# Attention heads issued one per gate unit instead of two per second gate unit

**Trace summary.** The page is one execution under the profiler, slowest core; times in us unless marked ns, Lnnn a source line. Parts: engine busy times, 40 slices in busy tenths (PEclk is TensorE's granted clock), DMA queues, the critical chain, the costliest instruction groups (busy, mean ns, idle before and its releaser), DMA issues.

```text
span 1162.0 us, 23578 instructions
## 1 busy us (share of the span) xinstructions
PE 962.2 (83%) x10387; PEld 849.6 (73%) x10387; DVE 525.0 (45%) x859; ACT 359.8 (31%) x541; POOL 46.3 (4%) x43
## 2 busy tenths in 40 slices
PE   5999999889999998999998867767676767676764
PEld 5999999889999987899887866646454545554542
DVE  4546667666565556778875641212020212111112
ACT  4445546453333335343754411010010000001011
POOL 0100001300000000000210200000000000000000
PEclk8999999999999998999999879988898888888887
DMA  9755423736555553455436777999999999999993
GB/s 332 237 170 171 137 73 91 254 130 206 190 180 181 180 182 109 146 156 170 128 128 229 267 301 304 393 420 422 419 422 421 422 422 422 423 423 424 422 421 142
DMA packets 121377, 310.02 MB, mean 267 GB/s; under 512 B 5637, under 2 KB 92361, under 8 KB 113001
## 3 DMA queue, kind: packets, MB, share of 16 engines
q1 hardware_dynamic: 119568, 304.66, 69.9%
q0 software_dynamic: 1008, 4.20, 1.0%
q10 hardware_dynamic: 744, 0.35, 0.1%
HBM read 308.14 MB, written 1.05 MB: 266 GB/s over the span
## 4 chain that ended last, share of the span: by engine, by line
PE 51%; issue 42%; DVE 3%; DMA 2%; ACT 1%; POOL 1%; SPq 0%; ACTq 0%; POOLq 0%; DVEq 0%
PE ps L672 16%; PE ps L674 15%; PE ps L673 15%; DMA arena<-in_w_proj_b 1%; PE ps L927 1%; DVE w_lo L1322 1%; PE ps L838 1%; PE ps L770 0%; PE ps L826 0%; DMA rows<-in_g_mix 0%; PE ps L816 0%; PE ps L805 0%; PE ps L804 0%; DVE h L1412 0%; DVE gates L1488 0%
## 5 line engine op out<-in xcount | busy, mean ns | idle before, releaser
L672 PE MATMUL ps<-x_hi,w_hi 128*128 128x256 f32 x928 | 267.4, 288 | 0.0
L673 PE MATMUL ps<-x_lo,w_hi 128*128 128x256 f32 x928 | 263.4, 284 | 0.0
L674 PE MATMUL ps<-x_hi,w_lo 128*128 128x256 f32 x928 | 263.3, 284 | 0.0
L1322 DVE TENSOR_TENSOR w_lo<-arena,w_hi 128x2048 fp32r<-128x2048 f32 (+3 forms) x83 | 165.5, 1997 | 65.0 <-ACT w_hi L1064 64.3
L999 PE MATMUL ps<-arena,xg 128*32 128x128 f32 x3968 | 137.2, 300 | 62.9 <-DMA arena<-in_w 55.6
L672 PEld LDWEIGHTS ps<-x_hi,w_hi 128*128 128x128 f32 x928 | 178.1, 192 | 5.4 <-issue 4.3
L999 PEld LDWEIGHTS ps<-arena,xg 128*32 128x32 f32 x3968 | 122.8, 121 | 79.7 <-DMA arena<-in_w 66.9
L673 PEld LDWEIGHTS ps<-x_lo,w_hi 128*128 128x128 f32 x928 | 178.1, 192 | 1.6 <-issue 1.0
L674 PEld LDWEIGHTS ps<-x_hi,w_lo 128*128 128x128 f32 x928 | 178.0, 192 | 0.2
L1064 ACT ACTIVATE w_hi<-arena 128x2048 fp32r<-128x2048 f32 (+3 forms) x83 | 138.5, 1671 | 48.9 <-PE ps L674 26.5
L1782 DVE TENSOR_TENSOR hid<-silu_e,ps 128x128 f32<-128x128 f32 x32 | 9.2, 288 | 188.5 <-ACT silu_e L1285 188.5
(11 more groups left out here) (274 smaller groups left out, 1330.3 us busy)
## 6 DMA issues: line engine op xcount, KB each, us to landing
arena<-in_w SPq DMA_DIRECT2D x93, 2048.0 KB, 24.0
arena<-in_w_in SPq DMA_DIRECT2D x43, 1024.0 KB, 5.3
arena<-in_w_ffn_in SPq DMA_DIRECT2D x22, 1024.0 KB, 5.1
arena<-in_w_ffn_out SPq DMA_DIRECT2D x11, 1024.0 KB, 4.9
arena<-in_w_out SPq DMA_DIRECT2D x8, 1024.0 KB, 6.1
third_w<-in_w SPq DMA_DIRECT2D x3, 2048.0 KB, 12.6
arena<-in_w_mem_kv SPq DMA_DIRECT2D x2, 1024.0 KB, 5.7
arena<-in_w_pool_o SPq DMA_DIRECT2D x4, 512.0 KB, 3.4
```

The costliest lines, as they stand in the source:

```text
L672: mm(dst, l_hi, r_hi, start=start, stop=False)
L673: mm(dst, l_hi, r_lo, start=False, stop=False)
L674: return mm(dst, l_lo, r_hi, start=False, stop=stop)
L1322: v.tensor_tensor(w_lo[:, u % 3, 0:n], ring[:, u % 3, 0:n], w_hi[:, u % 3, 0:n].bitcast(F32), ALU.subtract).then_inc(lo_ready, 1)
```

**Starting point.**

| | before |
|---|---|
| median of 3 runs | 1163.87 us (1162.25 to 1163.96) |
| the profiled execution | 1163.87 us, span 1162.0 us |
| TensorE busy over the span | 962.2 us (83%) |
| VectorE busy over the span | 525.0 us (45%) |
| ScalarE busy over the span | 359.8 us (31%) |
| TensorE busy from 100 to 180 us | 80.0 us of 80.0 us, granted clock 1.00 |
| VectorE busy from 100 to 180 us | 50.9 us |
| ScalarE busy from 100 to 180 us | 44.3 us |

**Reference program.**

```python
def stick_breaking_attention(q, k, v):
...
        z = jnp.einsum('bhqd,bhkd->bhqk', q_blk, kf) * scale
...
        log1m = jnp.where(mask, jax.nn.log_sigmoid(-z), 0.0)
        excl = lax.cumsum(log1m, axis=3, reverse=True) - log1m
        a = jnp.where(mask, jnp.exp(jax.nn.log_sigmoid(z) + excl), 0.0)
        return jnp.einsum('bhqk,bhkd->bhqd', a, vf)
...
    scores = jnp.einsum('bshd,bmhd->bhsm', q.astype(jnp.float32), mk.astype(jnp.float32))
    p = jax.nn.softmax(scores / float(np.sqrt(X_HEAD_DIM)), axis=-1)
    out = jnp.einsum('bhsm,bmhd->bshd', p, mv.astype(jnp.float32))
...
        merged = (gates[:, :, 0] * y_pool.astype(jnp.float32)
                  + gates[:, :, 1] * y_sb.astype(jnp.float32)
                  + gates[:, :, 2] * y_x.astype(jnp.float32)).astype(h.dtype)
```

**Change tried.** Before, every second gate unit is followed by one step with the scores of two heads, the middle of the two heads before them and the values of the pair before those. Now every gate unit k is followed by a step with the scores of head k and the middle of head k - 1; at odd k it has the values of heads k - 3 and k - 2 too. After the first unit of the branch outputs only the middle of head 11 is left, where the middles of heads 10 and 11 and the values of 8 and 9 stood; the values of 10 and 11 stay after the second. The waits of TensorE for its inputs follow: the queries of the cross-attention are waited for before head 0, the pool mixer's output before the step of head 1, the memory values before head 8. The heads of the second layer stay as they were.

```diff
     for k in range(12):
         unit(first["gate"] + k)
-        if k % 2:
-            plan.append(("heads", *([x, x + 1] if x >= 0 else [] for x in (k - 1, k - 3, k - 5))))
+        plan.append(("heads", [k], [k - 1] if k else [], [k - 3, k - 2] if k > 2 and k % 2 else []))
     plan.append(("sigmoid", 0, [(0, j) for j in range(4)]))
     start = first["merge"]
     for n in range(12):
         unit(start + n)
         if n == 0:
-            plan.append(("heads", [], [10, 11], [8, 9]))
+            plan.append(("heads", [], [11], []))
         elif n == 1:
             plan.append(("heads", [], [], [10, 11]))
...
-                if 0 in s_:
+                if s_ == [0]:
                     wait_out(pe, first["xq"])
+                if s_ == [1]:
                     pe.wait_ge(pool_out, 1)
-                if 8 in s_:
+                if s_ == [8]:
                     wait_out(pe, first["mv"])
```

**Predicted.** TensorE was taken to bound the stretch where the change acts; restarts of +1.2 us and a shorter end wait of -0.4 us gave +0.8 us on 1163.87 us, so 1164.6 us, 8 times in 10 between 1161.8 and 1167.8 us.

**After the run.** The edit cost 0.6% of the run time.

| | before | after |
|---|---|---|
| median | 1163.73 us (1162.25 to 1163.96, 5 runs) | 1169.18 us (1168.04 to 1173.95, 5 runs) |
| ratio of the times | | 1.006, interval 1.0043 to 1.0078 |
| span of the profiled execution | 1162.0 us | 1168.5 us |
| first gate unit evacuated | 94.20 us | 95.58 us |
| first finished sum of the branches cast | 199.66 us | 206.95 us |

The account below looks back on a forecast made before the run.

Parts of the forecast that it names:

- The change removes no matmul: On TensorE's path among the gate units: no matmul goes away, and only six more restarts add time, +1.2 us.
- Each of the six added steps costs a restart of 0.2 us: Twelve heads steps instead of six among the gates: six more restarts, 6 x 0.2 = +1.2 us on TensorE's path.
- The shorter lag from the scores to the middle: Lag of one gate unit instead of two: weights still ready before TensorE's middle, about 1 us in hand, no added time.
- 6.0 us estimated: Time from a unit's end to the finished weights of one head, with one exponential instead of two.
- 7.3 us were reckoned: TensorE's time until the next middle: 0.88 + 0.43 + 0.2 + 5.76 us, the 5.76 being a gate unit without heads.
- The way to a slower time that was named beside the forecast: Slack missing at eight stick-breaking heads, 0.4 us wait each, with restarts about 1168 us; slower by over 0.2% had 0.22.
- At the end, where the last middles wait for their weights: Only head 11 is left behind a short unit: about 0.3 us of wait instead of 0.7 us, -0.4 us.

**Why the prediction was wrong.**

The kernel was forecast at 1164.6 us, no measurable change, and 1167.8 us as the upper bound; it took 1169.18 us, a ratio of 1.006 (1.0043 to 1.0078), slower. The reasoning went through four steps. (A heads step is what TensorE does for the heads between two units; a middle is a head's product between its scores and its values, on all 128 rows.)

- **The change removes no matmul, so that TensorE's added cost is the extra restarts alone; the scores of one head were put at half of a pair's time.** This is the step that failed, and it is the main cause of the outcome. A restart is the 0.2 us by which the first matmul of a unit behind the heads is late. The matmuls are the same in number and in duration (428 ns), but before, the scores of an even and an odd head ran at the same time, on rows 0 to 63 and 64 to 127 of TensorE. A pair took 0.86 us and a single head takes 0.85 us; for cross-attention 1.07 us and 1.06 us. With every head in a step of its own, twelve single heads cost 8 x 0.85 + 4 x 1.06 = 11.0 us where six pairs cost 4 x 0.86 + 2 x 1.07 = 5.6 us: +5.5 us. The forecast halved 0.86 us to 0.43 us for one head. That the overlap is the cause, three runs show: with only a middle on all 128 rows put between the two heads' scores, in five of the six pairs and with plan and steps as before, the kernel lost 4.3 us (2.8 to 5.9); with the heads left neighbours but both on the same 64 rows (the odd heads then repeat the even heads' scores, in matmuls of the same number and shape) it lost 3.7 us (1.3 to 6.1); with a heads step at nearly every unit but the scores in pairs it lost nothing (-1.6 us, -3.6 to +0.2).
- **Each of the six added steps costs a restart of 0.2 us, together 1.2 us.** The size held for this kernel: the unit's first matmul took 0.31 or 0.32 us in the chain of waits instead of 0.12 us behind the steps with scores. That every heads step has this price was wrong. In the kernel with some middles in steps without scores, the unit went on at 0.12 us behind such a middle, and took 0.31 us behind the scores on 64 rows. The price comes with going back from 64 rows to 128, and the change has twelve such returns for six.
- **The shorter lag from the scores to the middle leaves about 1 us of slack.** This was right: no middle of a stick-breaking head waited. The weights were done 6.1 us behind the unit's end (6.0 us estimated). With a middle and one head's scores between them, two units' ends lay 7.67 us apart where 7.3 us were reckoned, since the scores of one head cost 0.85 us and not 0.43 us; so part of the slack of 1.1 to 2.4 us came from the very loss that was missed, and part from the values that some steps have ahead of the middle. The way to a slower time that was named beside the forecast, waits of 0.4 us at each of eight heads, did not happen; the kernel became slower in another way.
- **At the end, where the last middles wait for their weights, 0.3 us of wait are left of 0.7 us.** This was right: 0.2 us were left.

The sum with the mended term: 5.5 + 1.2 - 0.5 = +6.2 us. The stretch from the first gate unit to the first finished sum took 111.37 us instead of 105.46 us, +5.9 us, and the timed runs say +5 to +9 us. Behind the stretch little came back: the rest of the profiled execution took 961.6 us instead of 962.3 us.

The overlap could be read before the change was made. The group of the first score matmul showed sixteen instructions of 428 ns in 2.8 us of busy time, where 16 x 0.428 = 6.8 us laid end to end; and the chain of waits had the wider score matmuls of both heads as one piece of four instructions in 0.64 us, where a middle's two instructions of the same width took 0.43 us. Part of the first gap is plain pipelining: the same sixteen cover 5.6 us when no head overlaps another.

The Trainium skill, page "TensorE: Matmul & The Clock Gate", Part 3 on packing small matmuls, states that matmuls with few contraction rows run concurrently in the array when their operands start at partitions of different row groups. This case agrees: 0.86 us for two heads on different rows, 0.85 us for one alone, and 1.50 us for two on the same rows. The same page of the Trainium skill, section "Why this matters for your kernels", states that a single matmul with 32 contraction rows takes as long as one with 128. This case agrees for 64 rows: behind another head on the same rows the wider score matmul took 0.43 us, as long as a middle's of the same width on all 128 rows. Part 3 of that page of the Trainium skill also states that matmuls start and end strictly in program order. In this kernel the queue holds the wide and the narrow matmul of one head and then those of the next, two instructions each, and the timeline of TensorE before (start, duration) has them as

```profile
114.17 0.71 PE L797 MATMUL ps<-q,k 64*128 64x256 f32 x4
114.70 0.40 PE L798 MATMUL ps<-q,k 64*128 64x128 f32 x4
```

Both heads' wide matmuls start ahead of both narrow ones. With both heads on the same rows the chain had them by turns, in pieces of two. So here the measurement says that across row groups the order of the starts was not kept; the ends are modelled and can't show it.

**What to carry to other kernels.**

Before two small matmuls are scheduled apart, ask on which rows of TensorE they stand: if they contract over different halves, their pair costs as much as one of them, and splitting the pair doubles the cost though no instruction is added (0.86 us for two heads together, 0.85 us for each alone). Compare the busy time of a group with count times mean, before and after, or against a group of the same shape: a group that is busy for half as long as its like is overlapping. A finer interleaving of the middles and values was free here (-1.6 us, -3.6 to +0.2, with the scores kept in pairs); the pair of scores was the one thing to keep together.

**What the runs showed of the hardware.**

- Going over to matmuls on 64 rows and back costs about 0.2 us each way: the first score matmul took 0.63 us behind a middle and 0.43 us behind another one on the same rows, and the unit's first matmul behind the scores 0.31 us instead of 0.12 us.
- The product with the values, on all 128 rows but 64 columns wide, has the same price behind it: the first matmul of a middle took 0.63 us behind it and 0.43 us behind a unit or another middle, and the first of a unit 0.32 us.
- Two heads on different rows share that price too, since it falls once for the pair: their wide matmuls took 0.64 us together behind a middle, and those of one head alone 0.63 us.
- A gate unit that follows a product in plain float32 on all 128 rows goes on without any loss (0.12 us), although its own matmuls have operands of another type.
